# First two k blocks of the first key projection in plain fp32 for four token tiles at once, squares added on GpSimd, forget-gate logits ahead of the head transposes

**Profile.** How to read it: one execution, slowest core, us unless ns; L and a number is a source line. 1 busy time by engine, 2 the same in 40 slices (tenths; PEclk the granted TensorE clock), 3 DMA queues, 4 the chain that set the end, 5 groups by cost and what they waited for, 6 DMA issues and landing times.

```text
span 385.9 us, 4073 instructions; the slowest of 8 cores (379.8 to 385.9 us)
## 1 busy us (share of the span) xinstructions
PE 287.4 (74%) x1406; PEld 133.2 (35%) x1406; DVE 229.0 (59%) x590; ACT 108.8 (28%) x237; POOL 77.9 (20%) x85
## 2 busy tenths in 40 slices
PE   5898999999999999888646438347556666666655
PEld 4677784744656785254301001001000000001000
DVE  0598887776821211139797987888555555555443
ACT  3651756467851223033331030031000000000000
POOL 1001000000000000007728235244433232331000
PEclk9699999999999999999959566665755555555555
DMA  7999899799999903965999999999999999999992
GB/s 143 298 345 323 270 336 301 213 313 331 345 336 341 348 16 85 309 225 173 293 332 345 343 346 344 345 341 345 310 321 345 347 345 335 343 345 346 323 319 109
DMA packets 19161, 114.53 MB, mean 297 GB/s; under 512 B 2629, under 2 KB 3653, under 8 KB 6597
## 3 DMA queue, kind: packets, MB, share of 16 engines
q0 software_dynamic: 9360, 67.11, 51.2%
q1 hardware_dynamic: 9781, 47.16, 37.9%
HBM read 114.00 MB, written 0.26 MB: 296 GB/s over the span
## 4 chain that ended last, share of the span: by engine, by line
DMA 42%; PE 40%; DVE 10%; ACT 3%; issue 3%; SPq 1%; POOL 1%; DVEq 0%; POOLq 0%; ACTq 0%
DMA ring<-uv,idx 39%; PE PS L492 13%; PE PS L738 5%; PE PS L601 5%; PE PS L433 3%; PE PS L434 3%; PE PS L435 3%; DMA xT<-x_t 3%; PE PS L600 2%; PE PS L630 1%; PE PS L618 1%; PE PS L483 1%; DVE sq L1104 1%; PE PS L544 1%; DVE dot_junk L1325 1%
## 5 line engine op out<-in xcount | busy, mean ns | idle before, releaser
L738 PE MATMUL PS<-ring,diag 128*64 128x512 f32 x256 | 112.0, 987 | 80.5 <-DVE diag L1314 80.5
L1388 POOL DMA_INDIRECT ring<-uv,idx x63 | 71.0, 1127 | 233.6 <-DVE idx L1251 137.3
L1325 DVE CUSTOM_DVE_ANT_0 dot_junk<-ring,h2dup 128x1024 f32<-128x1024 f32 x64 | 78.3, 1223 | 47.7 <-DMA ring<-uv,idx 47.6
L738 PEld LDWEIGHTS PS<-ring,diag 128*64 128x64 f32 x256 | 18.0, 193 | 173.1 <-DVE diag L1314 171.4
L970 ACT ACTIVATE act<-dots 128x1 f32<-128x1 f32 x64 | 13.0, 203 | 164.1 <-DVE dots L1325 164.1
L1314 DVE TENSOR_SCALAR diag<-stack,act,gate 128x64 f32<-128x64 f32 x64 | 26.0, 406 | 18.0 <-ACT act L970 17.8
L433 PE MATMUL PS<-w_hi,h_hi 128*128 128x512 f32 x64 | 26.7, 418 | 5.7 <-DVE chunk_lo L1041 5.6
L434 PE MATMUL PS<-w_hi,h_lo 128*128 128x512 f32 x64 | 26.0, 406 | 0.0
L435 PE MATMUL PS<-chunk_lo,h_hi 128*128 128x512 f32 x64 | 25.9, 405 | 0.0
L492 PE MATMUL PS<-chunk,hTo 128*64 128x512 f32 x80 | 22.3, 601 | 0.0
L601 PE MATMUL PS<-PT,xin 128*128 128x384 f32 (+1 forms) x64 | 20.7, 446 | 0.0
(11 more groups left out here) (234 smaller groups left out, 388.0 us busy)
## 6 DMA issues: line engine op xcount, KB each, us to landing
chunk<-w_in SPq DMA_DIRECT2D x12, 1024.0 KB, 15.6
pq_chunk<-w_pq SPq DMA_DIRECT2D x8, 1024.0 KB, 17.7
w_value<-w_in SPq DMA_DIRECT2D x4, 1024.0 KB, 14.2
late_chunk<-w_in SPq DMA_DIRECT2D x2, 1024.0 KB, 14.1
xin<-x SPq DMA_DIRECT2D x4, 512.0 KB, 18.4
w_branch<-w_bf SPq DMA_DIRECT2D x2, 1024.0 KB, 21.7
w_branch<-w_bd SPq DMA_DIRECT2D x2, 1024.0 KB, 22.2
late_chunk<-w_out SPq DMA_DIRECT2D x2, 1024.0 KB, 27.9
```

The costliest lines, as they stand in the source:

```text
L738: ins = mm(PS[h * OWN:(h + 1) * OWN, 5 * W:6 * W], diag[:, j % 4, :], ring[j % RING][:, D + h * W:D + (h + 1) * W], start=(j == 0), stop=( ...
L1325: nc.vector.tensor_tensor_reduce(out=dot_junk, in0=ring[j % RING][:, 0:D], in1=h2dup, scale=1.0, scalar=0.0, op0=ALU.mult, op1=ALU.add, ac ...
L1388: nc.gpsimd.indirect_dma_start(ring[j % RING], None, uv, bass.IndirectOffsetOnAxis(ap=idx[:, j:j + 1], axis=0)).then_inc(gathered[j % RING ...
```

**Timings so far.**

| | us |
|---|---|
| timed executions | 407.45, 407.16, 389.22 |
| median | 407.16 |
| profiled execution, time | 387.68 |
| profiled execution, span of the slowest core (core 6) | 385.9 |
| PE / DVE / ACT / POOL busy in the span | 287.4 / 229.0 / 108.8 / 77.9 |
| chain that ended last: DMA / PE / DVE / ACT | 42% / 40% / 10% / 3% |

**Reference program.**

```python
def _rmsnorm(x, g):
    xf = x.astype(jnp.float32)
    y = xf * lax.rsqrt(jnp.mean(xf * xf, axis=-1, keepdims=True) + EPS)
    return (y * g.astype(jnp.float32)).astype(x.dtype)

# x is (1, 512, 1024); 16 meta tokens are put in front of it
h = _rmsnorm(hstream, norm_mix_g[layer])
proj = h @ w_in                      # 1024 deep: 8 k blocks of 128
...
dk = proj[..., DK_OFF:DV_OFF]        # 512 columns: the first key group
fk = proj[..., FK_OFF:FV_OFF]        # 512 columns: the second key group
dk = _rope(_rmsnorm(dk, diff_knorm_g), T)
f_logit = (proj[..., FF_OFF:GA_OFF] + b_forget)   # 8 columns
log_f = jax.nn.log_sigmoid(f_logit)
...
```

**Patch.** For the first two k blocks of the first key group, x times the gain is kept in fp32 (`h_raw`, in unused space), and the weights are used as they landed: one fp32 matmul per token tile and k block in place of three float32r matmuls, with no splits ahead of them. The first six k blocks are done for all four token tiles (`kv_first`), then `norms`, then the last two k blocks tile by tile. The splits of x for blocks 0 and 1, which the logits and the second key group still need, are made later. The squares are added by GpSimd and no longer by VectorE. The logits are done ahead of the first head transposes, and their small product for the meta tokens (`meta_row`) stands apart.

```diff
@@ -61,7 +61,8 @@
 
 META_ITEM = NT
 ITEMS = NT + 1
-FIRST_TILES = 3
+RAW = 2
+SPLIT_AT = [(j - RAW) % len(PIECES) + 1 for j in range(len(PIECES))]
 OWN_R, META_R = NT, NT + 1
 HEAD_ITEMS = [(0, 0), (0, 1), (0, 2), (0, 3), (0, META_ITEM), (1, META_ITEM), (1, 0), (1, 1), (2, 0), (1, 2), (1, 3)]
 HEAD_OF = {item: n for n, item in enumerate(HEAD_ITEMS)}
@@ -105,6 +106,7 @@
 
         h_hi = over("h_hi", "ring", R0, [KD, SEQ], F32R)
         h_lo = over("h_lo", "ring", R1, [KD, SEQ], F32R)
+        h_raw = over("h_raw", "V", 0, [RAW, SEQ])
         xsq = over("xsq", "ring", R3, [KD, SEQ])
         xT = over("xT", "ring", R1, [KD, SEQ])
         w_hi = [over(f"w_hi{i}", "ring", (R2, R3)[i], [KD, W], F32R) for i in range(2)]
@@ -249,7 +251,7 @@
         for i, n in enumerate("O PQ0 PQ1".split()):
             landed[n] = first_in[2 * i:2 * i + 2]
         branch_in = xT_in[0:2]
-        names = ("ones_ready last_v dve_step act_step pool_step cleared qbd_clear iota_ready sq_ready x_high h_split w_high w_split "
+        names = ("ones_ready last_v dve_step act_step pool_step cleared qbd_clear iota_ready sq_ready x_raw x_high h_split w_high w_split "
                  "own_ready hm_high hm_ready rstd_ready zr_copied r_cols_ready rT_mm meta_half xm_high xm_ready xn_ready "
                  "kv_item k_sq k_evac heads_ready headsT kT_copied k_ss k_std x_std q_done "
                  "f_mm z_copied f_neg f_soft cq_ready cq_moved dec_ready lam_dots lam_exp "
@@ -265,7 +267,7 @@
 
         order = {
             "PE": [
-                 ("kv", (0, 0)), ("norms", 0), ("kv", (0, 3)), ("headT", 0), ("logits", 0), ("kv", (0, 4)), ("headT", 1), ("kv", (1, 4)), ("headT", 2),
+                 ("kv_first", 0), ("norms", 0), ("kv", (0, 0)), ("kv", (0, 1)), ("kv", (0, 2)), ("kv", (0, 3)), ("logits", 0), ("headT", 0), ("kv", (0, 4)), ("headT", 1), ("meta_row", 0), ("kv", (1, 4)), ("headT", 2),
                  ("kv", (1, 0)), ("kv", (1, 1)), ("headT", 3), ("rT", 0), ("headT", 4), ("q", 0), ("kv", (1, 2)), ("headT", 5), ("kv", (1, 3)),
                  ("headT", 6), ("gate", (0, 0)), ("headT", 7), ("gate", (0, 1)), ("gate", (0, 2)), ("headT", 8), ("gate", (0, 3)), ("headT", 9),
                  ("gate", (1, 0)), ("headT", 10), ("score", 0), ("score", 1), ("score", 2), ("score", 3), ("gate", (1, 1)), ("PT", 0), ("score", 4),
@@ -275,9 +277,9 @@
                  ("out", 0), ("h2", 0), ("pq", 0), ("pqT", 0), ("keys", 0), ("pq", 1), ("pqT", 1), ("h2dup", 0), ("keys", 1), ("pq", 2), ("pqT", 2),
                  ("pq", 3), ("keys", 2), ("pqT", 3), ("keys", 3)],
             "ACT": [
-                 ("split", (0, 0)), ("square", 0), ("xsplit", 0), ("square", 1), ("xsplit", 1), ("split", (0, 1)), ("xsplit", 2), ("square", 2),
-                 ("split", (0, 2)), ("square", 3), ("split", (0, 3)), ("xsplit", 3), ("xsplit", 4), ("square", 4), ("split", (0, 4)), ("own", 0),
-                 ("norm", 0), ("post", 0), ("post", 1), ("headT", 0), ("norm", 1), ("post", 2), ("split", (1, 0)), ("split", (1, 1)),
+                 ("xraw", 0), ("square", 0), ("xraw", 1), ("square", 1), ("xsplit", 2), ("square", 2), ("split", (0, 2)), ("xsplit", 3),
+                 ("square", 3), ("split", (0, 3)), ("xsplit", 4), ("square", 4), ("split", (0, 4)), ("xsplit", 0), ("xsplit", 1), ("own", 0),
+                 ("norm", 0), ("post", 0), ("post", 1), ("norm", 1), ("post", 2), ("headT", 0), ("split", (1, 0)), ("split", (1, 1)),
                  ("split", (1, 2)), ("zcopy", 0), ("split", (1, 3)), ("post", 3), ("norm", 2), ("post", 4), ("headT", 1), ("headT", 2), ("post", 5),
                  ("lam", 0), ("headT", 3), ("post", 6), ("forget", 0), ("headT", 4), ("decay", 0), ("post", 7), ("post", 8), ("headT", 5),
                  ("xsplit_rows", 0), ("headT", 6), ("post", 9), ("headT", 7), ("post", 10), ("headT", 8), ("headT", 9), ("headT", 10), ("score", 0),
@@ -287,9 +289,8 @@
                  ("keys_mix", 7), ("value_diff", 0), ("gate_read", 1), ("ydT", 0), ("yf", 0), ("merge", 0), ("h2", 0), ("pq", 0), ("pqT", 0),
                  ("pq", 1), ("pqT", 1), ("h2dup", 0), ("soft", 0), ("pq", 2), ("pqT", 2), ("pq", 3), ("pqT", 3)],
             "DVE": [
-                 ("xsplit", 0), ("split", (0, 0)), ("square", 1), ("xsplit", 1), ("split", (0, 1)), ("xsplit", 2), ("split", (0, 2)),
-                 ("split", (0, 3)), ("xsplit", 3), ("square", 2), ("xsplit", 4), ("split", (0, 4)), ("square", 3), ("tables", 0), ("square", 4),
-                 ("own", 0), ("norm", 0), ("post", 0), ("post", 1), ("norm", 1), ("post", 2), ("split", (1, 0)), ("split", (1, 1)), ("split", (1, 2)),
+                 ("xsplit", 2), ("split", (0, 2)), ("xsplit", 3), ("split", (0, 3)), ("xsplit", 4), ("split", (0, 4)), ("xsplit", 0), ("xsplit", 1),
+                 ("tables", 0), ("own", 0), ("norm", 0), ("post", 0), ("post", 1), ("norm", 1), ("post", 2), ("split", (1, 0)), ("split", (1, 1)), ("split", (1, 2)),
                  ("split", (1, 3)), ("post", 3), ("post", 4), ("post", 5), ("lam", 0), ("forget", 0), ("post", 6), ("norm", 2), ("decay", 0),
                  ("post", 7), ("post", 8), ("post", 9), ("headT", 8), ("post", 10), ("score", 0), ("score", 1), ("score", 2), ("mix", 1), ("score", 3),
                  ("gate_read", 0), ("mix", 3), ("score", 4), ("score", 5), ("mix", 4), ("score", 6), ("mix", 5), ("score", 7), ("mix", 6), ("mix", 7),
@@ -428,23 +429,36 @@
 
             def parts(o, i, k, slot):
 
+                if k < RAW and slot == 0:
+                    return mm(o, h_raw[:, k, i * P:(i + 1) * P], chunk[slot][:, k, :], start=(k == 0), stop=False)
                 hi, lo = w_hi[slot][:, k, :], chunk_lo[slot][:, k, :]
                 t = slice(i * P, (i + 1) * P)
                 mm(o, h_hi[:, k, t], hi, start=(k == 0), stop=False)
                 mm(o, h_lo[:, k, t], hi, start=False, stop=False)
                 return mm(o, h_hi[:, k, t], lo, start=False, stop=(k == KD - 1))
 
+            def kv_first(_):
+
+                for k in range(PIECES[-1][0]):
+                    if k < RAW:
+                        pe.wait_ge(s["x_raw"], PIECE_OF[k] + 1)
+                        pe.wait_ge(first_in[PIECE_OF[k]], 16)
+                    else:
+                        pe.wait_ge(s["h_split"], PIECE_OF[k] + 1 - RAW)
+                        pe.wait_ge(s["first_split"], PIECE_OF[k] + 1 - RAW)
+                    for t in range(NT):
+                        parts(bank(t), t, k, 0)
+
             def kv(a):
 
                 g, i = a
                 n = HEAD_OF[a]
-                if n == 0:
-                    for k in range(KD):
-                        pe.wait_ge(s["h_split"], PIECE_OF[k] + 1)
-                        pe.wait_ge(s["first_split"], PIECE_OF[k] + 1)
-                        for t in range(FIRST_TILES):
-                            ins = parts(bank(t), t, k, 0)
-                    ins.then_inc(s["kv_item"], FIRST_TILES)
+                if n < NT:
+                    pe.wait_ge(s["h_split"], len(PIECES) - RAW)
+                    pe.wait_ge(s["first_split"], len(PIECES) - RAW)
+                    for k in range(PIECES[-1][0], KD):
+                        ins = parts(bank(n), n, k, 0)
+                    ins.then_inc(s["kv_item"], 1)
                     return
                 if n >= 4:
                     pe.wait_ge(s["k_evac"], n - 3)
@@ -460,6 +474,8 @@
                             ins.then_inc(s["meta_half"], 1)
                     ins.then_inc(s["kv_item"], 1)
                     return
+                if (g, i) == (1, 0):
+                    pe.wait_ge(s["h_split"], len(PIECES))
                 for k in range(KD):
                     if (g, i) == (1, 0) and k % 2 == 0:
                         pe.wait_ge(s["w_split"], k // 2 + 1)
@@ -510,11 +526,15 @@
             def logits(_):
 
                 pe.wait_ge(s["hm_ready"], 1)
+                pe.wait_ge(s["h_split"], len(PIECES))
                 for k in range(KD):
                     mm(bank(6)[0:2 * THIRD, :], hm[:, k, :], h_hi[:, k, :], start=(k == 0), stop=False)
                     mm(bank(6)[0:2 * THIRD, :], hm[:, k, :], h_lo[:, k, :], start=False, stop=(k == KD - 1))
                 for k in range(KD):
                     mm(PS[0:N_FOX, 7 * W:7 * W + N_META], wf[:, k, :], hTo[:, k, OWN:OWN + N_META], start=(k == 0), stop=(k == KD - 1))
+
+            def meta_row(_):
+
                 pe.wait_ge(s["r_cols_ready"], 1)
                 pe.wait_ge(const_in, 16 * 4)
                 mm(PS[0:N_FOX, 7 * W + N_META:7 * W + 2 * N_META], r_cols[0:N_META, NT, :], ident[0:N_META, 0:N_META],
@@ -770,12 +790,18 @@
 
             def xsplit(j):
 
+                act.wait_ge(xT_in[j], 16)
+                for k in range(*PIECES[j]):
+                    ins = nc.scalar.activation(h_hi[:, k, :], xT[:, k, :], ACT.Copy, scale=small[:, S_MIXG + k:S_MIXG + k + 1])
+                ins.then_inc(s["x_high"], 1)
+
+            def xraw(j):
                 if j == 0:
```

(30 more changed lines are left out.)

**After the run.** The kernel now needs 5.6% more time.

| | kernel before | changed kernel |
|---|---|---|
| executions of this comparison, us | 407.45, 407.16, 389.22, 387.76 | 409.18, 409.52, 410.77, 411.91 |
| median | 398.19 | 410.14 |
| profiled execution, span of its slowest core | 385.9 (core 6) | 407.4 (core 2) |
| mean granted TensorE clock of the cores | 0.781 to 0.805 | 0.725 to 0.743 |

The ratio that the comparison gives, changed to before, is 1.056, with an interval of 1.049 to 1.064. In every execution of the changed kernel all eight cores were granted a lower TensorE clock, and the ratio sets it against the two executions of the kernel before at 389.22 and 387.76 us, in which by their time no core was.

A forecast was written before the change was run, and what follows sets the result against it. TensorE was taken as the bound, fed by transfers at first and once held by VectorE. A gain of 0.7 us plus a few tenths from the new order summed to 0.9 us: likeliest 406.3 us, range 387.5 to 409.

The forecast's parts named there:

- a start of the matmuls in TensorE's wait: Before the third piece: eight fp32 matmuls can start at about 8 us and end between 15 and 18 us.
- an earlier end of the first key group: First tile ready at 31.6 us, evacuation before at 32.34; second key group starts near 47.5 in place of 48.40.
- the gain of 0.9 us: Up to the second key group: 0.7 us on the VectorE chain, a few tenths more by the new order.
- two levels: Whole kernel: three earlier executions lay at 389 and at 407 us, and the range must hold both.
- its strongest way to end slower: GpSimd's additions slow VectorE's splits, or half clock lasts through the fp32 matmuls: 3 us later, 410 us; slower 0.03.
- The price of fp32: First two k blocks: 0.88 us per fp32 matmul against 0.70 for three float32r, 1.5 us more TensorE work for eight.
- The sum: Whole kernel: the forecast's terms together, a gain of 0.9 us.
- 1.8 us less TensorE work: Behind 18.2 us: TensorE does 1.8 us less, but then waits for the VectorE split.
- at about 18.2: Third piece, behind the fp32 matmuls: its start stays at about 18.2 us.
- VectorE's slack: First key group: the 4.8 us of additions taken from VectorE lie in its idle time.
- its rival: GpSimd's additions slow VectorE's splits, all behind moves by 3 us: 410 us; slower had chance 0.03.
- 2.2 us for it: First tile's six matmuls behind the norms: norms at 29.4 us, tile ready at 31.6.

**Why the prediction was wrong.**

The forecast was 0.9 us off 407.2, by a start of the matmuls in TensorE's wait and an earlier end of the first key group. Measured were 410.1 us, and a ratio of 1.056 (1.049 to 1.064) to the undisturbed kernel before. Two steps failed: that both kernels are met at the lower and the higher clock alike, and the gain of 0.9 us itself.

**Main cause of the 5.6%: the granted TensorE clock.** In the changed kernel's profiled execution all eight cores were granted 0.81 from about 10 us to 174 us, but for 0.50 behind a pause of TensorE, where the kernel before had 1.00 from about 16 us to 180 us. Behind the start of the second key group the work is the same in both, nearly all of it TensorE's, and it took 143.8 us up to the first gather in place of 126.2. That is 17.6 of the 21.5 us between the two slowest cores; the gathers behind it took the same 211 us. Within one execution of the changed kernel two cores at 0.81 ended at 404.6 and 406.7 us and six at full clock at 383.9 to 388.4, so the clock is the size of the loss, whatever sets it off. The prediction named 389 and 407 us as two levels "with nothing of the kernel between them", and took it for given that both kernels visit them alike. That is the first step that failed: in this comparison the changed kernel was at the lower clock in all four executions, and the kernel before ran two of its four at 388 and 389 us.

**The second step that failed is the gain of 0.9 us.** The 407.2 us it was taken from is the slower of the two levels already, so what brought 410.1 us is not the clock alone: the changed kernel is later at either clock. In a later comparison on one chip the slower core of a pair ended at 387.9 us in place of 384.6 where the clock was full, and at 407.5 in place of 403.1 where it was lower (there the moment at which the kernel before lost its clock is not on record). The prediction had named such a loss of 3 us as its strongest way to end slower, at 410 us, with GpSimd's additions or a half clock as the cause, and still closed its range at 409. That 410 was met so closely is in part luck, as it also took four executions with all cores at the lower clock.

**What sets the lower clock off is not settled.** Cores 0 and 1, 2 and 3, 4 and 5, 6 and 7 lose it together; such a pair is called down here, and its slower core then ends above 399 us. In the changed kernel's first profiled execution it fell while the eight fp32 matmuls ran, which had begun at full clock behind the warm-up. In other executions of kernels with these matmuls a pair fell only at about 28 or 52 us, inside float32r matmuls, or at 72 us. No kept trace of the kernel before, or of the change without fp32, has a pair down, so where their clock falls isn't known. With the additions taken off GpSimd and the pause filled, 23 of 24 pairs of cores went down where the kernel before had 1 of 44, so GpSimd's additions aren't needed for it. With the eight fp32 matmuls added to the kernel before and nothing else changed, 15 of 28 went down against 14 of 68. With the whole change but no fp32 it was 8 of 20 (before 11 of 28, the same share) and 5 of 48 (before 19 of 68). With the fp32 matmuls moved behind the third piece it was 1 of 16. This points at fp32 work at full clock in the first 14 us, and no more than that. The changed kernel itself went down in 16 of 16, 10 of 60 and 20 of 24 pairs in three comparisons, the last two on one chip, and without the warm-up in 7 of 24 (before 11 of 28). So early fp32 work is not enough by itself, and whether it, chance or the state of the chip at the time made the first comparison what it was stays open, as does what differed between the comparisons. The kernel without fp32 wasn't run in a comparison in which the changed kernel had most pairs down.

The Trainium skill, "TensorE: Matmul & The Clock Gate", section "Seeing it yourself", tells of a peak-current limit at 13/16 of 2.4 GHz that takes a whole die and holds while the load lasts. It comes, the page says, once three cores of a die run dense matmuls. By that rule the changed kernel's 0.81 is this limit, and the traces agree on the level. They differ on the rest: here pairs of cores went down and not dies, the kernel before kept 1.00 on all eight cores through 120 us of work on all of them, and the clock of the changed kernel came back at 174 us on a core whose TensorE was busy without a break from 166 to 176 us. That the current sets it no run here shows.

**At full clock the change is slower too, by 0.6%.** Where no pair was down, the ratio was 1.006 (1.003 to 1.009), 391.0 against 389.0 us in the middle. With the fp32 form undone and the rest kept it was the same 1.006 (1.003 to 1.009), so at equal clock fp32 won nothing, and the rest of the change costs about 2 us. Point by point:

- The price of fp32 was right: 16 records, two to a matmul and so eight matmuls, took 7.17 us at full clock, 0.90 each where 0.88 was forecast. Added to the kernel before, the eight moved its undisturbed pairs by 0.4 us (385.0 against 384.6).
- They started at 5.8 us and not at 8, and kept the full clock, as forecast where the pair wasn't down. But they were done at about 13 us, and TensorE then stood still until the third piece. The sum gave this pause no price. On a core at full clock:

```profile
5.84 7.17 PE L433 MATMUL PS<-chunk,h_raw 128*128 128x512 f32 x16
17.04 0.77 PE L436 MATMUL PS<-w_hi,h_hi 128*128 128x512 f32 x1 [4.04 <-DVE chunk_lo L1058]
```

```profile
14.00:16.00 2.00, 0.00 (x0) 0.00 (x0) 2.00 (x3) 0.34 (x1) 1.21 (x1) 1.00 0.95 300
16.00:18.00 2.00, 0.96 (x2) 0.83 (x3) 0.90 (x1) 1.48 (x3) 0.00 (x0) 0.59 1.02 404
18.00:20.00 2.00, 2.00 (x6) 1.57 (x5) 1.09 (x1) 2.00 (x3) 1.12 (x1) 0.50 1.01 267
20.00:22.00 2.00, 2.00 (x6) 1.52 (x6) 2.00 (x2) 2.00 (x4) 1.72 (x2) 0.50 1.02 300
```

  Behind the pause the clock is 0.50 until about 22 us. The 48 matmuls up to the norms took 12.4 to 13.9 us on the six full-clock cores of that execution, where 11.1 was forecast: 1.3 to 2.8 us more, as much as or more than the 1.4 us that six matmuls fewer gave. (The prediction's 1.8 us less TensorE work behind the third piece is those six, 72 in place of 78, and so 1.4 us; its sum didn't use it.) The kernel before has the same half clock, but ahead of its third piece, where it waits for data in any case.
- The third piece of x and weights (k blocks 2 and 3) was forecast "at about 18.2", untouched. GpSimd's additions hold VectorE's split of x up: 3.43 us in place of 1.42 for two blocks. The third piece's matmuls start 7.1 us behind ScalarE's first work on its x on all eight cores of that execution, against 5.1 in the kernel before and with the additions back on VectorE, where nothing else came later. From that first work to the second key group it is 38.4 us in the changed kernel, 36.7 with the additions back on VectorE and 35.1 in the kernel before, in the middle of the full-clock cores: the additions on GpSimd cost 1.7 of the 3.3 us between the two kernels. That they had lain in VectorE's slack was right. The prediction named the slower splits only as its rival. The Trainium skill, "SBUF — State Buffer", section "🔬 SBUF: two separate sides", says that a VectorE instruction with two SBUF inputs and a GpSimd instruction that reads SBUF exclude each other for their whole length; the trace agrees, as far as it goes: VectorE's two blocks took 2.0 us longer while GpSimd did two additions in 2.93 us.
- The first tile's last six matmuls now stand behind the norms: from the norms to the first tile's evacuation 2.5 us in place of 1.55. The sum had 2.2 us for it, so this step is 0.3 us off.
- At the second key group this adds up to 48.4 us in the middle of the six full-clock cores against 46.15 of the eight before, where x came later, and the spans of undisturbed pairs rise from 384.6 to 387.9 us. With the pause filled and the additions back on VectorE, a pair at 0.81 ended at 403.4 us and the changed kernel's beside it at 406.5, so these two causes are worth 3.1 us at that clock. With float32r in place of fp32, and so without the new pause, the second key group starts 37.9 and 38.2 us behind that first work in two executions, hardly earlier than the changed kernel's 38.4: the half clock used up what fp32 saved. How much each is worth alone at the end is open, and the new order alone was not run: with the additions alone back on VectorE the undisturbed pairs ended at 388.4 us, no earlier.

**What to carry to other kernels.**

Where a timed kernel shows two levels, first ask which granted clock stands behind each, core by core, and whether the change alters how often the lower one comes: here that was worth 18 us, and the forecast effect 1 us. Filling TensorE's early wait with heavy work is not free: in some comparisons here, not in all, the clock fell while the filling ran and stayed lower for the whole dense stretch, and if the filling ends before the data are there, the half clock behind the new pause falls on work that counts. And before work is put on an idle GpSimd, look at which VectorE instructions run beside it and whether one of them feeds TensorE.

**What the runs showed of the hardware that was not expected.**

- The 0.81 comes in pairs of cores (0 and 1, 2 and 3, and so on), in all comparisons, and for the kernel before in 1 of 44 to 11 of 28 pairs. It set in at 10 to 12 us, at about 28, 52 or 72 us, or only behind 160 us, where it cost little. The kept traces of kernels with the eight early fp32 matmuls behind the warm-up have 12 pairs down, and 11 of them fell at 10 to 12 us.
- At a granted 0.81 the float32r matmuls of 512 columns follow each other every 0.262 us and at 1.00 every 0.23 us: 1.14 times slower, and not 1.23. The 16 fp32 matmuls of the query projection take 8.56 us at 0.81 and 7.02 at 1.00, a factor of 1.22:

```profile
67.20 8.56 PE PS L508 x32
```

- One kernel on one chip gave 10 of 60 pairs down in one comparison and 20 of 24 in another, while the kernel before went from 14 of 68 to 1 of 44, the other way.
- Without any warm-up the clock was 1.00 from the first matmul on, at 5.1 to 6.5 us, and stayed so to 14 us on all eight cores.
